# Steps of the expert list moved between tiles, six banks for its lookups, and marks by token made by GpSimd in pieces

### What is the reference?

```python
def peer(xn, w_query, sub_keys1, sub_keys2, expert_u, expert_v):
    q = (xn @ w_query).reshape(b, s, PEER_HEADS, PEER_QUERY)
    s1 = jnp.einsum('bshd,hkd->bshk', q[..., :half], sub_keys1)
    s2 = jnp.einsum('bshd,hkd->bshk', q[..., half:], sub_keys2)
    v1, i1 = lax.top_k(s1, PEER_TOPK)
    v2, i2 = lax.top_k(s2, PEER_TOPK)
    cand = (v1[..., :, None] + v2[..., None, :]).reshape(b, s, PEER_HEADS, PEER_TOPK * PEER_TOPK)
    sc, ci = lax.top_k(cand, PEER_TOPK)
    eidx = (jnp.take_along_axis(i1, ci // PEER_TOPK, axis=-1) * PEER_KEYS
            + jnp.take_along_axis(i2, ci % PEER_TOPK, axis=-1))
    gate = jax.nn.softmax(sc.astype(jnp.float32), axis=-1).astype(xn.dtype)
    ...
        act = jnp.einsum('cd,chkd->chk', xc, expert_u[ec])
        w = gc * jax.nn.gelu(act)
        return jnp.einsum('chk,chkd->cd', w, expert_v[ec])

    xn2 = rmsnorm(h, g_pre2[l]) * (1.0 + scale2) + shift2
    y2 = peer(xn2, w_query[l], sub_keys1[l], sub_keys2[l], expert_u[l], expert_v[l])
    h = h + gate2 * rmsnorm(y2, g_post2[l])
```

### What does the change do?

The steps of the list are put at other tiles, mostly earlier up to the lookups, and the split of the picks, the gates by token and the listed gathers later. The lookups go round six PSUM banks where they went round four, so that a lookup waits for the mask of the one six before it. The marks by token, one VectorE instruction over 32 tokens, become 32 GpSimd instructions over one token each, two after each of the issues 20 to 35.

```diff
-LOOK_BANK = (4, 5, 2, 3)
+LOOK_BANK = (4, 5, 2, 3, 1, 7)
 BOTH = TOK // 2
 PAIRG = 8
-ROUTE_AT = {1: 2, 7: 3}
-EXP_AT = {2: 2, 8: 3}
+ROUTE_AT = {1: 2, 6: 3}
+EXP_AT = {2: 2, 7: 3}
 GATES_AT = {0: 1, 4: 2, 10: 3}
-MARK_AT = {3: 0, 11: 1}
-TALLY_AT = {5: 0, 13: 1}
-TURN_AT = {6: (0, 1), 8: (2, 3), 14: (4, 5), 16: (6, 7)}
-LOOK_AT = {17: (0, 1), 18: (2, 3), 20: (4, 5, 6, 7)}
-FIND_AT = {19: (0, 1, 2, 3), 21: (4, 5, 6, 7)}
-LIST_AT = (30, 33, 36, 40, 44, 48, 52)
+MARK_AT = {3: 0, 9: 1}
+TALLY_AT = {5: 0, 11: 1}
+TURN_AT = {6: (0, 1), 8: (2, 3), 12: (4, 5), 13: (6, 7)}
+LOOK_AT = {15: (0, 1), 16: (2, 3), 17: (4, 5), 20: (6, 7)}
+FIND_AT = {19: (0, 1, 2, 3), 23: (4, 5, 6, 7)}
+TOKENS_FROM = 20
+LIST_AT = (32, 35, 38, 42, 46, 50, 53)
...
+            def mark_tokens(c):
+
+                if c == 0:
+                    pool.wait_ge(s_tok, 1)
+                    pool.wait_ge(s_hot_p, HOTS)
+                for t in range(2 * c, 2 * c + 2):
+                    last = nc.gpsimd.tensor_scalar(hot_t[:, t, :], asc[:], by_tok[:, 0, t:t + 1], None, ALU.is_equal)
+                last.then_inc(s_hot_t, 1)
...
+                if TOKENS_FROM <= n < TOKENS_FROM + BOTH // 2:
+                    mark_tokens(n - TOKENS_FROM)
                 if n in LIST_AT:
                     gather_listed(LIST_AT.index(n))
...
-            def mark_tokens():
-
-                dve.wait_ge(s_hot_p, HOTS)
-                v.tensor_tensor(hot_t[:], by_tok[:, 0, :].unsqueeze(2).to_broadcast([P, BOTH, KEYS]),
-                                asc[:].unsqueeze(1).to_broadcast([P, BOTH, KEYS]), ALU.is_equal)
...
-                if n == 15:
+                if n == 14:
                     list_places()
                     dve.wait_ge(s_tok_p, 1)
-                    link(v.tensor_copy(by_tok[:, 0, :], bank[6][:, 0:BOTH]))
-                if n == 23:
-                    mark_tokens()
+                    v.tensor_copy(by_tok[:, 0, :], bank[6][:, 0:BOTH]).then_inc(s_tok, 1)
                 if n in FIND_AT:
                     find(FIND_AT[n])
-                    if n == 21:
+                    if n == 23:
                         split_picks()
-                if n == 25:
+                if n == 28:
                     list_gates()
-                if n == 31:
+                if n == 35:
                     dve.wait_ge(s_gall_p, 1)
...
-                if q >= 4:
-                    pe.wait_ge(s_found, q - 3)
-                pe.wait_ge(s_turned, HOTS if q % 4 > 1 else q + 1)
+                if q >= 6:
+                    pe.wait_ge(s_found, q - 5)
+                pe.wait_ge(s_turned, HOTS if LOOK_BANK[q % 6] in (2, 3) else q + 1)
...
+                pe.wait_ge(s_hot_t, (c + 1) * PAIRG // 2)
                 for t in range(c * PAIRG, (c + 1) * PAIRG):
...
-                if n == 13:
+                if n == 11:
                     turn_by_token(0, parts[:, 0, :]).then_inc(s_tok_p, 1)
...
-                if n == 23:
+                if n == 26:
                     pe.wait_ge(s_lists, STEP["found"])
...
-                if 26 <= n < 26 + BOTH // PAIRG:
-                    add_gates(n - 26)
-                if 25 <= n < 33:
+                if 26 <= n < 34:
 
                     matmul(bank[1][:], ones[:], xn2d[:, 0, :], True, True)
+                if 29 <= n < 29 + BOTH // PAIRG:
+                    add_gates(n - 29)
```

More of the change, by code:

```diff
@@ L367, in build @@
         s_look = sem("places_looked_up")
+        s_hot_t = sem("keys_by_token_marked")
+        s_tok = sem("keys_by_token_ready")
         s_found = sem("places_masked")
@@ L1016, in look @@
                 r = slice(q * HOTG, (q + 1) * HOTG)
-                v.tensor_tensor(hot_b[:, r, :], bank[LOOK_BANK[q % 4]][:].rearrange("p (i n) -> p i n", i=HOTG), hot_b[:, r, :],
+                v.tensor_tensor(hot_b[:, r, :], bank[LOOK_BANK[q % 6]][:].rearrange("p (i n) -> p i n", i=HOTG), hot_b[:, r, :],
                                 ALU.mult).then_inc(s_found, 1)
@@ L1414, in look_up @@
                     pe.wait_ge(s_lists, STEP["places"])
-                if q >= 4:
-                    pe.wait_ge(s_found, q - 3)
-                pe.wait_ge(s_turned, HOTS if q % 4 > 1 else q + 1)
+                if q >= 6:
+                    pe.wait_ge(s_found, q - 5)
+                pe.wait_ge(s_turned, HOTS if LOOK_BANK[q % 6] in (2, 3) else q + 1)
                 for i in range(HOTG):
-                    last = matmul(bank[LOOK_BANK[q % 4]][:, i * P:(i + 1) * P], turned[:, q * HOTG + i, :], place_of[:, 1, :], True, True)
+                    last = matmul(bank[LOOK_BANK[q % 6]][:, i * P:(i + 1) * P], turned[:, q * HOTG + i, :], place_of[:, 1, :], True, True)
                 last.then_inc(s_look, 1)
```

### What does the profiler show before the change?

The page is one execution under the profiler, slowest core; times in us unless marked ns, Lnnn a source line. Parts: engine busy times, 40 slices in busy tenths (PEclk is TensorE's granted clock), DMA queues, the critical chain, the costliest instruction groups (busy, mean ns, idle before and its releaser), DMA issues.

```text
span 392.4 us, 4220 instructions; the slowest of 8 cores (383.1 to 392.4 us)
## 1 busy us (share of the span) xinstructions
PE 284.3 (72%) x1429; PEld 146.1 (37%) x1429; DVE 249.1 (63%) x485; ACT 115.3 (29%) x319; POOL 100.8 (26%) x105
## 2 busy tenths in 40 slices
PE   0629689998842983983528767855699999976895
PEld 0629674435210221442103415424155545423421
DVE  2879638787482203196799996567997736333563
ACT  1351212123200022230443362410322435433344
POOL 4033020000000000026113264211553447843440
PEclk9999688899985886899565989698589999989899
DMA  7999999999999999999999999998299999999970
GB/s 209 327 334 340 316 361 335 346 342 340 340 337 340 338 347 339 340 342 322 333 334 347 326 337 305 336 340 279 57 305 338 334 358 297 337 340 337 315 254 31
DMA packets 19146, 122.97 MB, mean 313 GB/s; under 512 B 3602, under 2 KB 3874, under 8 KB 4916
## 3 DMA queue, kind: packets, MB, share of 16 engines
q0 software_dynamic: 10656, 63.25, 48.0%
q1 hardware_dynamic: 8290, 59.30, 44.7%
q10 hardware_dynamic: 180, 0.16, 0.1%
HBM read 133.65 MB, written 0.26 MB: 341 GB/s over the span
## 4 chain that ended last, share of the span: by engine, by line
PE 42%; DMA 24%; DVE 20%; issue 6%; ACT 4%; SPq 2%; POOL 1%; DVEq 0%; POOLq 0%
PE bank L1123 38%; DMA ring<-in_wstream 12%; DMA raw<-in_expert_uv,eidx 12%; DVE prod L1080 6%; PE bank L1173 2%; DVE mod L746 1%; DVE found L1026 1%; DVE hot_b L993 1%; SPq L410 1%; DVE place_of L1004 1%; ACT wd L697 1%; DVE cand L962 1%; DVE cand L965 1%; PE bank L1337 1%; ACT junk L609 1%
## 5 line engine op out<-in xcount | busy, mean ns | idle before, releaser
L1123 PE MATMUL bank<-raw,wd 128*64 128x512 f32 x256 | 80.2, 725 | 44.3 <-ACT wd L697 43.9
L1080 DVE SCALAR_TENSOR_TENSOR prod<-raw,xn2d 128x1024 f32<-128x1024 f32 x64 | 78.4, 1225 | 34.2 <-DMA raw<-in_expert_uv,eidx 25.5
L504 POOL DMA_INDIRECT raw<-in_expert_uv,eidx x32 | 36.3, 1135 | 189.1 <-DVE eidx L970 119.6
L746 DVE SCALAR_TENSOR_TENSOR mod<-ring,csm,mod 128x512 f32<-128x512 f32 (+1 forms) x64 | 66.0, 1031 | 10.8 <-DMA ring<-in_wstream 4.9
L1123 PEld LDWEIGHTS bank<-raw,wd 128*64 128x64 f32 x256 | 15.6, 152 | 88.1 <-ACT wd L697 73.8
L507 POOL DMA_INDIRECT raw<-in_expert_uv,eidx x29 | 33.5, 1156 | 39.5 <-PE bank L1123 34.1
L686 ACT ACTIVATE gel<-actv 128x1 f32<-128x1 f32 x64 | 12.9, 201 | 89.6 <-DVE prod L1080 84.2
L1123 PE MATMUL bank<-ring,xw 128*64 128x512 f32 (+1 forms) x80 | 26.4, 701 | 1.3 <-DMA ring<-in_wstream 1.3
L697 ACT ACTIVATE wd<-keep,wg 128x64 f32<-128x64 f32 x64 | 22.3, 348 | 2.1
L1173 PE MATMUL bank<-latw,xa 128*128 128x160 f32 x64 | 13.7, 383 | 5.9 <-ACT xa L560 5.9
L1123 PE MATMUL bank<-ring,xn2T 128*64 128x256 f32 x128 | 16.5, 415 | 0.7 <-ACT xn2T L631 0.7
(11 more groups left out here) (247 smaller groups left out, 429.7 us busy)
## 6 DMA issues: line engine op xcount, KB each, us to landing
ring<-in_wstream SPq DMA_DIRECT2D x50, 1024.0 KB, 19.5
latw<-in_lat_w SPq DMA_DIRECT2D x2, 832.0 KB, 26.3
tab<-in_tab SPq DMA_DIRECT2D x1, 1571.5 KB, 37.0
xa<-in_xa_rest SPq DMA_DIRECT2D x1, 1536.0 KB, 20.1
key_sb<-in_keys SPq DMA_DIRECT2D x1, 1024.0 KB, 24.5
raw<-in_expert_uv,eidx POOLq DMA_INDIRECT x61
xa<-in_xa_first SPq DMA_DIRECT2D x1, 512.0 KB, 8.1
wkT<-in_k_upT SPq DMA_DIRECT2D x1, 256.0 KB, 35.6
```

What stands on the lines that cost most here:

```text
L504: nc.gpsimd.indirect_dma_start(target, None, expert_uv, index).then_inc(s_got[n % NB], 16)
L746: last = v.scalar_tensor_tensor(m, rows_in, csm[:, 2, k:k + 1], m, ALU.mult, ALU.add)
L1080: v.scalar_tensor_tensor(prod[:], raw[:, n % NB, 0, :], 1.0, xn2d[:].rearrange("p e n -> p (e n)"), ALU.mult, ALU.mult, accum_out=actv[:, ...
L1123: return nc.tensor.matmul(o, l, r, start=bool(first), stop=bool(last))
```

### How fast was the old version?

| | |
|---|---|
| median of 3 runs | 390.96 us (389.54 to 400.7) |
| the profiled execution | 394.17 us |
| its span, slowest core (core 1) | 392.4 us |
| spans of the other cores | 383.1 to 387.1 us |
| busy share of the span, core 1 | TensorE 72%, VectorE 63%, ScalarE 29%, GpSimd 26% |
| DMA over the span | 122.97 MB, mean 313 GB/s |

### What was expected?

DMA engines, saturated at about 340 GB/s, were taken as the limit; closing a 9.8 us hole, less 1 to 2 us for a rest of it, gave 390.96 - 8.2 = 382.8 us, between 378.5 and 389.

### What happened to the run time?

The kernel now needs 1.5% more time.

| | before | changed |
|---|---|---|
| median | 391.63 us (6 runs) | 398.44 us (6 runs, 395.14 to 400.93) |
| ratio, 95% interval | | 1.0148 (1.0098 to 1.0198) |
| profiled execution, span of its slowest core | 394.17 us, 392.4 us | 395.14 us, 393.4 us |
| TensorE's mean granted clock, slowest core | 0.861 | 0.816 |

The account below looks back on a forecast made before the run.

Parts of the forecast that it names:

- The early steps close the hole of the DMA: Core 1, 265 to 285 us: earlier tally, transposes and lookups cut 11 us of delay, covering 9.8 us of lost DMA time.
- The later steps "don't change" the rest: Bytes, the stretch after tile 36 and the tail stay the same, so the saved DMA time should reach the end.
- step 3: After issues 20 to 35: GpSimd's 32 pieces at about 0.41 us, 13 us in all, hidden with seven gathers in flight.
- The other side: GpSimd's pieces run several times longer, delaying issues and gate sums; new hole around tiles 29 to 36, about 394 us; 0.05.

### Why was the prediction wrong?

The changed kernel took 398.44 us and was 1.5% slower than before (interval 1.0% to 2.0%), where 382.8 us was forecast. The cause lies in two parts of the change that the forecast took to be free, and together they cost about twice what its first part gains. The main cause is the new place of the late steps (gates by token, gate sums, listed gathers), 10.5 us by medians; the second is the 32 pieces on GpSimd, about 4 us. Each was measured by moving it back. The steps in order of time:

1. *The early steps close the hole of the DMA.* Right. The forecast saw that the waits of 4.14 and 3.48 us at the lookups and the 4.42 us of marks let VectorE and TensorE fall behind, until all eight buffers were full and 9.8 us of DMA time were lost on the slowest core. With the early half alone (early routes, tally and lookups, six banks, marks on VectorE, late steps untouched) the kernel took 383.58 us against 390.85 us. That is 7.3 us of the 8.2 us forecast, and the DMA share in the two stretches rose from 0.81 and 0.21 to 1.00 and 0.99.

2. *The later steps "don't change" the rest, so the gain reaches the end.* This is the step that failed most: the forecast put the new place of the late steps at nothing, without a reason. With the marks on VectorE in both, the kernel with the late steps moved took 394.07 us and the one with them as before 383.58 us: 10.5 us. Of these, 6.0 us are where the gate sums stand (64 matmuls of 14 columns, a quarter of them in each of four tiles): put two tiles later, they gave 6.0 us back both with the marks on GpSimd (398.44 to 392.47 us) and with the marks on VectorE (394.07 to 388.06 us). The size is less certain than the two equal differences suggest. By the ratios to the kernel before (1.0148 to 1.0018, and 0.9966 to 0.993) they are 1.3% and 0.4%, and the late steps as a whole are 1.7% (0.9966 against 0.9797), no more than the pieces of step 3.

   What the traces show in the changed kernel is this. VectorE makes the gates by token and two rounds of modulation between two dots, TensorE stands idle for about 4 us, and its clock falls to 1.2 GHz. Only one tile of work comes before the gate sums; with the early half alone it is two. On three cores the clock was back at 2.4 GHz when the sums began, and their first 16 matmuls took 1.85 to 1.87 us. On the other five it was not, they took 3.43 us, and the clock then stayed at 1.2 GHz for 15 to 30 us, while TensorE was busy without a gap. A tile with its sums took 7.13 us there and 3.75 us on a core with the clock back. Spans were 391.7 to 393.4 us on the three cores with the longest stretch and 382.8 to 383.2 us on the three with none. With the sums two tiles later, and with the early half alone, the first 16 sums took 1.85 or 1.96 us on all eight cores. VectorE's copy of the finished sums stands between two dots: it waited 9.12 us for them on core 1 (16.49 us with the marks on VectorE), and the DMA share fell to 0.72 behind it (0.45 over 15 us there). The time is that of the slowest core, so a stretch that hits a core only sometimes hits the metric often. That the place of the sums costs time is shown by moving them. That it does so through the clock is read from the traces and fits the change and the kernel with only the marks moved back. It doesn't fit every core: with the sums two tiles later, core 7 had 13 us at 1.2 GHz and ended at 385.8 us, while core 0, without such a stretch, ended last at 392.0 us. Why the clock doesn't come back under this work stays open.

   The Trainium skill, on "TensorE: Matmul & The Clock Gate", Part 1 ("The HAM clock gate"), says that the default state is throttled and that activity releases it. The trace agrees on the three cores that were back at 2.4 GHz within 5 us, and differs on the other five, where TensorE was busy for 15 to 30 us and stayed at 1.2 GHz. In the same part the Trainium skill puts the penalty of the ramp at under 1% of a typical kernel's span; here the spans of the cores with the long stretch and with none differ by about 9 us of 393 us.

3. *GpSimd's 32 pieces take 0.41 us each and hide behind seven gathers in flight.* Wrong in size and in the claim. They took 995 ns on the mean, 31.5 us in all. The 0.41 us is the mean of eight copies of the same shape in the first half of the kernel (from 29 to 54 us), away from the tiles. The trace of the changed kernel shows how a piece depends on what VectorE does beside it: one pair beside masks read out of PSUM and a reduction, and one beside a dot and a modulation step:

```profile
261.46 1.21 POOL L489 TENSOR_SCALAR hot_t<-asc,by_tok 128x128 f32<-128x128 f32 x2
...
275.06 2.85 POOL L489 TENSOR_SCALAR hot_t<-asc,by_tok 128x128 f32<-128x128 f32 x2
```

```profile
276.05 2.70 DVE L760 SCALAR_TENSOR_TENSOR mod<-ring,csm,mod 128x1024 f32<-128x1024 f32 x2
```

   So a piece took 0.6 us beside masks out of PSUM and a reduction, and up to 1.4 us beside VectorE's instructions on two SBUF operands. The Trainium skill, on "SBUF — State Buffer", section "SBUF: two separate sides", says that VectorE's instructions with two SBUF inputs and GpSimd's that read SBUF take turns at a shared port pair, each for its whole length; the trace agrees, most plainly in the kernel that has both the pieces and VectorE's marks, where a pair of pieces took 7.05 us across the marks of 4.41 us and the dots on both sides of them. GpSimd was busy 9.1 to 9.6 of 10 us from 245 to 295 us, and the issues of tiles 20 to 31 took 40.8 us (237.33 to 278.08 us on core 1); with the early half alone, where GpSimd only issues, they took 24.9 us. The gathers in flight ran out under this steady delay: the DMA share of core 1 was 0.64 from 285 to 295 us, and about 1.0 with the marks back on VectorE. Moved back, the marks gave 4.4 us by medians, once with the sums where the change has them (398.44 to 394.07 us) and once with them two tiles later (392.47 to 388.06 us); by the ratios it is 1.8% and 0.9%. Added to the early half alone, with VectorE's marks kept, the pieces cost 8.6 us (383.58 to 392.23 us), of which some 5 us may be their collision with those marks.

4. *The other side.* The forecast named as the way to a slower kernel that the pieces run several times longer and open a new hole around tiles 29 to 36, about 394 us, and gave slower than 2% one chance in twenty. The pieces do that in part, with 4.4 us and not 10. They didn't delay the gate sums: TensorE had no idle time before any of the four groups of sums, on any core. The forecast didn't name the late steps or TensorE's clock, although the rows it rested on showed a granted clock of 0.50 in the stretch ahead of the sums.

By medians the change adds up like this, each step being the difference between two kernels: 390.85 us before; the early half takes off 7.3 us; the late steps add 4.5 us with the sums two tiles later, and 6.0 us more for the sums where the change has them; the pieces add 4.4 us. Such a chain ends at the measured 398.44 us whatever the cause, so its sum is no evidence. What tests it is that the place of the sums and the place of the marks were each worth the same whether the other was moved or not. Open is what makes up the 4.5 us. It can include shorter dips of the clock in the sums, since with both moved back two of eight cores still show 0.66 and 0.70 from 300 to 315 us. How much the later listed gathers have of it wasn't measured.

### What carries over to other kernels?

When steps are moved together, price each of them, also those that move by only a few tiles: here the late steps were taken to be free and undid the gain. Look at what TensorE does between its last idle stretch and a group of small matmuls. Where the clock had fallen in that stretch and one tile of work came between, the small matmuls began at half clock on five of eight cores and stayed there; with two or three tiles between they began at full clock on all eight. Judge by all cores, since the clock takes another way on each. Work put on GpSimd between its DMA issues has to be priced beside VectorE's instructions on two SBUF operands: here the pieces stretched twelve issues from 24.9 to 40.8 us, and the DMA engines ran short.

### What did the runs show of the hardware?

- TensorE can be busy without a gap and stay at 1.2 GHz for 30 us: three cores, 285 to 315 us, granted clock 0.50 and busy 15.00 of 15 us twice, in a mix of 512-column and 14-column matmuls. The same program on three other cores of the same execution was back at 2.4 GHz within 5 us. What went with it was the clock at the first 14-column matmuls: 16 of them took 1.85 to 1.87 us on these three and 3.43 us on the five cores that stayed low. With the sums two tiles later core 7 went from 2.4 down to 1.2 GHz in the midst of such work, at about 302 us.
- GpSimd instructions of 0.6 us can be held for the whole of a VectorE instruction: a pair took 7.05 us, and not 1.21 us, across one of 4.41 us and the dots on both sides of it. GpSimd's DMA issues were stretched as well: one took 3.23 us in the kernel before, from 277.59 us on, while VectorE's 4.42 us of marks ran, against 0.94 us for most.
